# Value bias added by VectorE as it reads the bank, in a fused mLSTM and band-attention layer

**Profiler page.** The page is one execution under the profiler, slowest core; times in us unless marked ns, Lnnn a source line. Parts: engine busy times, 40 slices in busy tenths (PEclk is TensorE's granted clock), DMA queues, the critical chain, the costliest instruction groups (busy, mean ns, idle before and its releaser), DMA issues.

```text
span 1406.3 us, 29640 instructions; the slowest of 8 cores (1396.5 to 1406.3 us)
## 1 busy us (share of the span) xinstructions
PE 1267.4 (90%) x8782; PEld 656.5 (47%) x8782; DVE 845.9 (60%) x1565; ACT 803.1 (57%) x1640; POOL 331.8 (24%) x524
## 2 busy tenths in 40 slices
PE   3768768999989998899989998999979998899996
PEld 2334445455544554445544454445534554445552
DVE  4376554644677466764677576764677466764443
ACT  3666744655546665575756555565746665576430
POOL 5313321244211131112211132112211131112212
PEclk9869988999999999999999999999999999999998
DMA  9986742398763545456453655445453545456471
GB/s 196 215 174 172 159 84 76 86 204 207 200 187 94 181 150 171 130 176 214 136 187 98 193 160 158 135 150 182 128 190 96 181 151 164 137 163 217 142 223 67
DMA packets 125673, 222.69 MB, mean 158 GB/s; under 512 B 22396, under 2 KB 24208, under 8 KB 125264
## 3 DMA queue, kind: packets, MB, share of 16 engines
q1 hardware_dynamic: 104384, 197.18, 45.3%
q0 software_dynamic: 20384, 22.36, 10.8%
q10 hardware_dynamic: 752, 1.27, 0.4%
HBM read 200.79 MB, written 40.17 MB: 171 GB/s over the span
## 4 chain that ended last, share of the span: by engine, by line
PE 71%; DVE 9%; issue 8%; ACT 6%; DMA 4%; POOL 2%; DVEq 0%; SPq 0%; ACTq 0%; POOLq 0%
PE ps_B L692 37%; PE ps_B L864 7%; PE ps_B L704 7%; PE ps_B L876 6%; DVE sb_CA L1252 4%; PE ps_B L789 4%; DMA wscr<-sb_ring 3%; PE ps_B L805 2%; ACT sb_CA L976 2%; PE ps_B L705 1%; ACT sb_TH L1026 1%; DMA sb_xin<-x_p 1%; PE ps_B L683 1%; PE ps_B L715 1%; PE ps_B L676 1%
## 5 line engine op out<-in xcount | busy, mean ns | idle before, releaser
L692 PE MATMUL ps_B<-sb_hT,sb_ring 128*128 128x512 bf16 x2816 | 682.0, 388 | 13.9 <-ACT sb_QR L1001 3.7
L692 PEld LDWEIGHTS ps_B<-sb_hT,sb_ring 128*128 128x128 bf16 x2816 | 264.6, 100 | 301.0 <-issue 50.6
L1101 ACT ACTIVATE sb_PT<-ps_B 128x512 bf16<-128x512 f32 x280 | 167.5, 603 | 83.1 <-PE ps_B L789 82.9
L1252 DVE SCALAR_TENSOR_TENSOR sb_CA<-sb_zr,sb_cpack,sb_CA 128x512 f32<-128x512 bf16 x192 | 147.2, 767 | 22.7 <-ACT sb_mixT L962 4.9
L876 PE MATMUL ps_B<-sb_ring,sb_mixT 128*128 128x512 bf16 x512 | 131.7, 405 | 11.7 <-POOL sb_mixT L1573 8.0
L1573 POOL TENSOR_TENSOR sb_mixT<-sb_scr 128x512 bf16<-128x512 f32 x64 | 86.5, 1351 | 223.6 <-DVE sb_scr L1435 205.4
L1015 ACT ACTIVATE sb_thg<-ps_B,sb_bfm_h 128x512 bf16<-128x512 f32 x120 | 83.2, 694 | 92.6 <-PE ps_B L692 90.4
L704 PE MATMUL ps_B<-sb_ring,sb_hT 128*128 128x512 bf16 x512 | 120.9, 379 | 0.3 <-issue 0.2
L968 ACT ACTIVATE sb_zr<-ps_B,sb_cpack 128x512 bf16<-128x512 f32 x64 | 44.3, 692 | 134.4 <-PE ps_B L692 74.2
L1435 DVE SCALAR_TENSOR_TENSOR sb_scr<-sb_thg,ps_B 128x512 f32<-128x512 bf16 x120 | 81.4, 686 | 61.9 <-PE ps_B L864 52.6
L1260 DVE SCALAR_TENSOR_TENSOR sb_qkT<-sb_TH,sb_CA 128x512 bf16<-128x512 bf16 x64 | 46.9, 733 | 117.1 <-ACT sb_TH L1026 117.0
(11 more groups left out here) (254 smaller groups left out, 1851.5 us busy)
## 6 DMA issues: line engine op xcount, KB each, us to landing
sb_ring<-wscr SPq DMA_DIRECT2D x476, 256.0 KB, 3.3
sb_ring<-w_all POOLq DMA_DIRECT2D x68, 256.0 KB, 8.7
wscr<-sb_ring SPq DMA_DIRECT2D x68, 256.0 KB, 6.6
sb_xin<-x_p SPq DMA_DIRECT2D x30, 512.0 KB, 4.7
sb_ybuf<-x_p SPq DMA_DIRECT2D x56, 256.0 KB, 3.7
y_p<-sb_ybuf SPq DMA_DIRECT2D x56, 256.0 KB, 2.5
v_p<-sb_stage SPq DMA_DIRECT2D x8, 256.0 KB, 2.1
k_p<-sb_KTr POOLq DMA_DIRECT2D x2, 1024.0 KB, 6.0
```

The lines of the kernel that those rows point to most:

```text
L692: i = pe.matmul(bank(s)[:, 0:NT], lhsT=wv[:, kc, :], rhs=hTv[p][:, kc, 0:NT], start=(kc == 0), stop=(kc == 7))
L1101: act.activation(out=PT[:, nb * 512:(nb + 1) * 512], in_=bank(s)[:, :], func=AF.Exp, scale=0.125) \
L1252: dve.scalar_tensor_tensor(out=acc, in0=zr[z][:, jt:jt + 512], scalar=cw[:, ch * 4 + jt:ch * 4 + jt + 1], in1=acc, op0=ALU.mult, op1=ALU.a ...
```

**Starting point.**

- median of 3 runs: 1408.29 us (1407.3 to 1408.3)
- profiled execution: 1407.82 us; span of the slowest core 1406.3 us
- TensorE busy: 1267.4 us (90%)
- VectorE busy: 845.9 us (60%)
- ScalarE busy: 803.1 us (57%)
- GpSimd busy: 331.8 us (24%)
- chain that ended last: PE 71%, DVE 9%, issue 8%, ACT 6%, DMA 4%, POOL 2%

**Reference program.**

```python
def in_projection(x, norm_g, w_in, b_in):
    h = rms_norm(x, norm_g)
    z = jnp.einsum("btd,de->bte", h, w_in) + b_in      # D_IN columns
    ...                                                # mq mk mv mo mz mi mf aq ak av az gm ga
# mLSTM branch: causal conv + silu on mq, mk; chunked recurrence over q, k, mv
# attention branch: per-head rms_norm of aq, ak; band of 512 + 64 keys; values av
def merge_out(x, h_m, mz, h_a, az, gm, ga, w_bm, w_ba, w_out):
    u_m = jnp.einsum("btc,cd->btd", h_m * jax.nn.silu(mz), w_bm)
    u_a = jnp.einsum("btc,cd->btd", h_a * jax.nn.silu(az), w_ba)
    mix = jax.nn.sigmoid(gm) * u_m + jax.nn.sigmoid(ga) * u_a
    return x + jnp.einsum("btd,de->bte", mix, w_out)
```

**Modification.** The bias rows of `mv` and `av` are held on all 128 partitions (`btm`, 128x1024). The ninth matmul and `sel2` are gone; the eighth one closes the group. A new VectorE step `tv`, placed right behind the group, adds the bias as it reads the bank and writes the value tile, and in the last tile of a sequence does so a second time into the staging buffer. ScalarE's copies are gone. The bank is held until `tv`. The mask constant loses a part that was not read.

```diff
@@ bank_uses
-    if kind in ("xb", "gt", "fm", "tm", "gc", ...
+    if kind in ("xb", "gt", "fm", "gc", ...
         return [s]
+    if kind == "tm":
+        return [("tv",) + s[1:]]
@@ plan
+        light += [(at[("tm", i, name, j)] + 0.95, ("tv", i, name, j)) for name in TM for j in range(4)]
+    light += [(at[("tm", 0, name, j)] + 0.97, ("tv", SM, name, j)) for name in TM for j in range(2)]
@@ build_pass
-    ... b_tm = din("b_tm", [2, 512]); sel2_d = din("sel2", [2, 256])
+    ... b_tm = din("b_tm", [128, 1024])
-    vmask_d = din("vmask", [128, 3 * 128])
+    vmask_d = din("vmask", [128, 2 * 128])
-        vmk = sb("vmk", [128, 384], BF16)
-        btm = sb("btm", [2, 512], BF16)
-        sel2 = sb("sel2", [2, 256], BF16)
+        vmk = sb("vmk", [128, 256], BF16)
+        btm = sb("btm", [128, 1024], BF16)
@@ tensor_program, kind == "tm"
-                    W.wait_ge(*C.total("c_small"))
-                        pe.matmul(bank(s)[0:n, :], lhsT=hTv[p][:, kc, c0:c0 + n], rhs=v3(chunk(q), 2)[:, kc % 2, :], start=(kc == 0), stop=False)
-                    pe.matmul(bank(s)[0:n, :], lhsT=sel2[0:2, mi * 128:mi * 128 + n], rhs=btm[0:2, :], start=False, stop=True) \
-                        .then_inc(*tick("p_acc", s, ...))
+                        i = pe.matmul(bank(s)[0:n, :], lhsT=hTv[p][:, kc, c0:c0 + n], rhs=v3(chunk(q), 2)[:, kc % 2, :],
+                                      start=(kc == 0), stop=(kc == 7))
+                    i.then_inc(*tick("p_acc", s, ...))
@@ scalar_program: the branch kind == "tm" is removed
-                        act.activation(out=vav[p][0:n, j, :, 0:128], in_=v3(bank(s)[0:n, :], 4), func=AF.Copy) \
-                            .then_inc(*tick("a_v", (t, j), ends=[room(s)]))
...
-                            act.activation(out=stage[0:n, j % 2 * 512:j % 2 * 512 + 512], in_=bank(s)[0:n, :], func=AF.Copy) \
-                                .then_inc(*tick("a_vo", (t, j), ends=[room(s)]))
@@ vector_program
+                elif kind == "tv":
+                    name, j = s[2], s[3]
+                    f = ("tm",) + key
+                    n, m0 = T.subs[j]["n"], 512 * TM.index(name)
+                    bias = btm[0:n, m0:m0 + 512]
+                    W.wait_ge(*at("p_acc", f)); W.wait_ge(*at("o_set", "all")); W.wait_ge(*C.total("c_small"))
+                    if name == "mv":
...
+                        dve.tensor_tensor(out=vav[p][0:n, j, :, 0:128], in0=v3(bank(f)[0:n, :], 4), in1=v3(bias, 4), op=ALU.add) \
+                            .then_inc(*tick("d_v", (t, j), ends=[room(f)]))
+                    else:
...
+                        i = dve.tensor_tensor(out=vdst, in0=v3(bank(f)[0:n, :], 8), in1=v3(bias, 8), op=ALU.add)
+                        i.then_inc(*tick("d_av", (t, j), ends=[] if T.last else [room(f)]))
+                        if T.last:
...
+                            dve.tensor_tensor(out=stage[0:n, j % 2 * 512:j % 2 * 512 + 512], in0=bank(f)[0:n, :], in1=bias, op=ALU.add) \
+                                .then_inc(*tick("d_vo", (t, j), ends=[room(f)]))
@@ those that read the values wait for d_v, d_av, d_vo where they waited for a_v, a_av, a_vo
```

More of the change, by code:

```diff
@@ L189, in bank_uses @@
         return [("fv",) + s[1:]]
-    if kind in ("xb", "gt", "fm", "tm", "gc", "as", "ac", "at", "mh", "go") or kind == "ft" and s[2][0] == "a":
+    if kind in ("xb", "gt", "fm", "gc", "as", "ac", "at", "mh", "go") or kind == "ft" and s[2][0] == "a":
         return [s]
+    if kind == "tm":
+        return [("tv",) + s[1:]]
     if kind in ("gb", "ass"):
@@ L429, in build_pass @@
     w_all = din("w_all", [68, 128, 1024]); w_g = din("w_g", [128, 288])
-    cpack_d = din("cpack", [128, 160]); b_tm = din("b_tm", [2, 512]); sel2_d = din("sel2", [2, 256])
+    cpack_d = din("cpack", [128, 160]); b_tm = din("b_tm", [128, 1024])
     relb_t = din("relb_t", [128, 8 * 2 * 128])
@@ L562, in build_pass @@
         EBMv = EBM[:].rearrange("p (h j q) -> p h j q", h=8, j=2)
-        vm = v3(vmk[:], 3)
+        vm = v3(vmk[:], 2)
         hTv = {0: v3(hT2[0][:], 8), 1: v3(hT2[1][:], 8), 2: v3(hTs[:], 8)}
@@ L696, in tensor_program @@
                     n, c0 = T.subs[j]["n"], T.subs[j]["c0"]
-                    mi = TM.index(name)
-                    W.wait_ge(*C.total("c_small"))
                     for e in turn(*room(s)):
@@ L703, in tensor_program @@
                         W.wait_ge(*at(*arrival(q)))
-                        pe.matmul(bank(s)[0:n, :], lhsT=hTv[p][:, kc, c0:c0 + n], rhs=v3(chunk(q), 2)[:, kc % 2, :], start=(kc == 0), stop=False)
-                    pe.matmul(bank(s)[0:n, :], lhsT=sel2[0:2, mi * 128:mi * 128 + n], rhs=btm[0:2, :], start=False, stop=True) \
-                        .then_inc(*tick("p_acc", s, ends=[(f"hT{p}", t)] if s == HT_END[t] else []))
+                        i = pe.matmul(bank(s)[0:n, :], lhsT=hTv[p][:, kc, c0:c0 + n], rhs=v3(chunk(q), 2)[:, kc % 2, :],
+                                      start=(kc == 0), stop=(kc == 7))
+                    i.then_inc(*tick("p_acc", s, ends=[(f"hT{p}", t)] if s == HT_END[t] else []))
                 elif kind == "ft" and s[2][0] == "a":
@@ L796, in tensor_program @@
                     nk = len(keyt)
-                    W.wait_ge(*at("d_PT", key)); W.wait_ge(*at("a_av", (t, 3))); W.wait_ge(*at("o_set", "all"))
+                    W.wait_ge(*at("d_PT", key)); W.wait_ge(*at("d_av", (t, 3))); W.wait_ge(*at("o_set", "all"))
                     if nk == 5:
@@ L834, in tensor_program @@
                     j, hg = s[2], s[3]
-                    W.wait_ge(*at("o_PTs", (t, j))); W.wait_ge(*at("o_set", "all")); W.wait_ge(*at("a_av", (t, 1))); W.wait_ge(*at("l_sv", j))
+                    W.wait_ge(*at("o_PTs", (t, j))); W.wait_ge(*at("o_set", "all")); W.wait_ge(*at("d_av", (t, 1))); W.wait_ge(*at("l_sv", j))
                     for e in turn(*room(s)):
@@ L1042, in scalar_program @@
                     act.activation(out=rstd[:, 0:NT], in_=rstd[:, 0:NT], func=AF.Exp, scale=-0.5).then_inc(*tick("a_rstd", key))
[L1043 to L1051, removed]
-                        act.activation(out=vav[p][0:n, j, :, 0:128], in_=v3(bank(s)[0:n, :], 4), func=AF.Copy) \
-                            .then_inc(*tick("a_v", (t, j), ends=[room(s)]))
[L1054 to L1066, removed]
-                            act.activation(out=stage[0:n, j % 2 * 512:j % 2 * 512 + 512], in_=bank(s)[0:n, :], func=AF.Copy) \
-                                .then_inc(*tick("a_vo", (t, j), ends=[room(s)]))
-                        else:
-                            act.activation(out=vdst, in_=v3(bank(s)[0:n, :], 8), func=AF.Copy) \
-                                .then_inc(*tick("a_av", (t, j), ends=[room(s)]))
                 elif kind == "ma":
@@ L1130, in vector_program @@
                                           in0=relt[:, k * 1024:(k + 1) * 1024].rearrange("p (h j q) -> p h j q", h=4, j=2),
-                                          in1=bc(vm[:, 1:3, :], [128, 4, 2, 128], 1), op=ALU.mult).then_inc(*tick("d_eb", k))
+                                          in1=bc(vm, [128, 4, 2, 128], 1), op=ALU.mult).then_inc(*tick("d_eb", k))
                     continue
@@ L1333, in vector_program @@
                                                  in1=rstd[:, 0:NT], op0=ALU.mult, op1=ALU.mult).then_inc(*tick("d_k", (t, c4), ends=done))
+                elif kind == "tv":
[5 more added lines that the diff above has]
+                    if name == "mv":
+                        if not sm:
+                            for e in turn(f"va{p}_{j}", t):
+                                W.wait_ge(*e)
+                        dve.tensor_tensor(out=vav[p][0:n, j, :, 0:128], in0=v3(bank(f)[0:n, :], 4), in1=v3(bias, 4), op=ALU.add) \
+                            .then_inc(*tick("d_v", (t, j), ends=[room(f)]))
+                    else:
+                        if sm:
+                            vdst = Vn[0:n, j, :, 0:64]
+                        else:
+                            if t > 0:
+                                W.wait_ge(*at("p_o", (t - 1, 3, 1)))
+                            if t == 1:
+                                W.wait_ge(*at("p_o", (SM, 1, 1)))
+                            vdst = Vv[0:n, T.slot, j, :, 0:64]
+                        i = dve.tensor_tensor(out=vdst, in0=v3(bank(f)[0:n, :], 8), in1=v3(bias, 8), op=ALU.add)
+                        i.then_inc(*tick("d_av", (t, j), ends=[] if T.last else [room(f)]))
+                        if T.last:
+                            for e in turn(f"st{j % 2}", s):
+                                W.wait_ge(*e)
+                            dve.tensor_tensor(out=stage[0:n, j % 2 * 512:j % 2 * 512 + 512], in0=bank(f)[0:n, :], in1=bias, op=ALU.add) \
+                                .then_inc(*tick("d_vo", (t, j), ends=[room(f)]))
                 elif kind == "mb":
@@ L1461, in pool_program @@
                     if q == 2:
```

(16 more changed lines are left out.)

**After the run.** Run time went up by 0.59%.

| | before | after |
|---|---|---|
| median | 1408.78 us | 1416.82 us |
| ratio of times | | 1.0059 (95% interval 1.0041 to 1.0076) |
| profiled execution | 1407.82 us | 1419.81 us |
| mean granted TensorE clock, by core | 0.961 to 0.966 | 0.949 to 0.956 |
| matmuls on TensorE | 8782 | 8714 |

Ratios, and times in us worked out from them, leave out runs that fell into a slower state of the chip, as one of the six of the kernel before did. The whole interval lies above 1, so the loss is small and clear of noise.

What follows compares the result with a forecast made beforehand. The prediction took TensorE to bound the kernel where the change acts. From 1408.3 us it took 21.8 and 3 for the bias matmuls, added 5 for waits and 2.2 for the fill: about 1391 us, range 1383 to 1401.

Steps and rivals of the forecast that it cites:

- the only bound of the value stretch: Around the fourth tile's values the chain of waits is TensorE alone: 1.73 us per value group, 0.32 us per bias matmul.
- the 25 us of the sum: Removing 68 bias matmuls gains 21.8 us of the chain plus about 3 us on groups behind: 25 us at most.
- The removal: 68 bias matmuls leave TensorE's chain: 21.8 us gained, plus about 3 us for some half of the groups behind.
- The waits on VectorE: TensorE waiting on VectorE's in-order queue, for banks freed later and the recurrence's masked scores made later: 5 us charged.
- The price of the bias matmul: In the value stretches, 0.32 us each in the chain, plus up to 0.10 us for some half of the groups behind.
- VectorE's additions: In the value stretches, 78 evictions moved from ScalarE at about 651 ns each: 51 us more for VectorE.
- some 60% busy: VectorE's load before the change, rising to about 80% in the value stretches.
- near full in the fourth and eighth tiles: VectorE, at about 80% in the value stretches after the change, comes near full in these two tiles.
- a way to the other side: VectorE delays banks and recurrence operands 0.7 us in most of 32 subtiles; about 25 us new waits, 1411 us; slower 0.08.
- The larger bias row: In the fill, 512 KB of f32 bias on full DMA engines costs 2.5 us; the smaller mask returns 0.3.

**Why the prediction was wrong.**

In this part tiles are numbered from 0, and the value stretch of a tile is where its value groups alternate with the query groups (first half) and the key groups (second half). The gate columns are eight small matmuls at the end of the first half.

**The main cause.** The prediction took TensorE to be the only bound of the value stretch, because the chain of waits there was TensorE alone, and so counted the time of each bias matmul as time of the kernel. That step failed. A chain names the engine that is last, not by how much. VectorE's queue stood just behind it: in the first half of the stretch it ran some 11 us with no pause behind another engine, and the gate columns wait, by way of ScalarE, for a gates' step in that queue. With the bias matmuls left out and nothing else changed the kernel took 0.9958 of its time, 5.9 us less, not the 25 us of the sum: TensorE came 1.7 us earlier to the gate columns of a tile, where it had had 0.8 us to spare, and waited the other 0.9 us, 5.7 us in all.

With half of the query scalings (VectorE's multiplications of the normalised queries) taken off VectorE as well it took 0.9886, against 0.997 for those scalings left out alone: 11.8 us, and that wait fell to 1.4 us. The changed kernel with half of the scalings left out took 0.9936, 17.3 us less than the changed kernel, where the same omission gave the kernel before 4.2 us. So the work in VectorE's in-order queue in the value stretches held back a good part of the saving, and the additions on top of it turned the rest into a loss. It isn't shown to hold back all of it: with half the scalings left out the removal was still worth 11.8 us and not 28.

**The sum, term by term.** The removal was put at 24.8 us gained and measured 5.9. The waits on VectorE were put at 5 us; the additions by VectorE instead of copies by ScalarE, at the same place and with the same order of banks, cost 12.0 us (1.0059 against 0.9974). The place and the order of banks had no term and measured 2.2 us, which is within the noise. Together that is 8.3 us, the measured loss.

**The price of the bias matmul: right, if low.** The prediction had 0.32 us each, plus up to 0.10 us for half of the groups behind. Where no wait follows, the next group starts 0.41 to 0.42 us earlier. 68 of them would be 28 us. In tiles 1 to 7 the second half of each value stretch won its 0.41 us nearly four times; the first half won them and gave them back at the gate columns.

**VectorE's additions: sized right, placed wrong.** It forecast 651 ns each and 51 us in all; one takes 690 ns and VectorE's busy time rose by 43.8 us. The 651 ns was a mean over two sizes; the full size took 679 ns. The Trainium skill, page "VectorE: DVE Perf Modes", section "Why PSUM operands drop a tier", says that an fp32 operand in PSUM keeps VectorE at its plain rate. The trace agrees: 690 ns for 512 elements a partition from PSUM, while a multiplication of 1024 bf16 elements in SBUF takes 684 ns in the median. What failed here is the term of 5 us for waits on VectorE. The prediction started from some 60% busy, the mean of the run, but in the first half of the fourth tile's stretch the kernel before had VectorE busy for 12.31 of 16.50 us, 75% (core 3; busy us of PE, PEld, DVE, ACT, POOL, then clock, DMA share, GB/s):

```profile
583.50:600.00 16.50, 16.50 (x91) 7.53 (x89) 12.31 (x20) 10.24 (x18) 2.62 (x4) 1.00 0.18 49
```

The prediction did call VectorE near full in the fourth and eighth tiles, and had a way to the other side, 1411 us by some 25 us of new waits on VectorE, at a chance of 0.08. The outcome, 1417 us, is near it, but by another sum: 12.0 us from the additions, and a saving that had mostly not shown before they were there.

**The clock, left out.** A wait can cost more than its length. Mean time at half clock rose from 105 to 133 us a core, and with the bias matmuls left out alone to 126 us. In that kernel, gaps of 0.89 and 0.34 us were followed by eight matmuls in 3.39 us instead of 1.89, at a granted clock of 0.55, for the most part at its lower level of 1.2 GHz. Behind such gaps the half clock came in 25 of 36 cases. The Trainium skill, page "TensorE: Matmul & The Clock Gate", Part 1, says "the default state is throttled, and activity releases the throttle". The trace agrees in that the slow stretches lie behind idle ones: in the changed kernel the second value group of the small tile (the decode tokens) ran at 3.57 us for eight matmuls behind 3.93 us of idle time.

**The order of banks, left out.** Holding the value banks longer gave 284 of 1427 bank uses another step to follow. In the first tile the fourth value group, the second of the small tile, then waits 3.9 us for the bank of the first query group, which VectorE reads late; in the old list it followed the first value group, which ScalarE had copied, and did not wait; TensorE's wait, 2.9 us for a copy of ScalarE's, came one step later. With ScalarE doing the copies at the new place and in the new order that wait was there too, 4.0 us, and the first tile lost 5.1 us; with the old place and order it lost none. What releases the wait is the reading of the query bank, which had not moved, so this wait comes from the order; which part of the rest is the place and which the banks no run separates. Putting the old order of banks back under VectorE's additions made it 1.0292.

**The larger bias row: not seen.** The prediction charged 2.2 us to the fill for 512 KB of bias. From the first heavy group to the first query group the kernel after took 1.0 us less, and the kernel with ScalarE's copies and the same larger row 0.1 us more than before. DMA was as busy as before, as the window of 0 to 60 us shows (busy us of each engine, clock, DMA share, GB/s; core 5 after):

```profile
0.00:60.00 60.00, 36.37 (x288) 19.04 (x288) 25.27 (x38) 30.35 (x59) 28.79 (x71) 1.00 1.01 213
```

**What to carry to other kernels.**

Before moving work onto an engine or taking it off the one that the chain names, look at the next engine's timeline in that same stretch: if it has no idle time, the saving can stop at its queue, as here, where 28 us of removed matmuls gave 5.9. A busy share over the whole run (60% here) says nothing of a 12 us stretch in which an in-order queue is full. If an eviction changes engine in a kernel with a planned list of PSUM banks, plan the banks anew, then look at who follows whom; and reckon with the half clock that may follow a new wait of TensorE.

**What the runs showed of the hardware that was not expected.**

- A bias matmul with two rows of weights costs 0.42 us between eight-matmul groups, where a full 128-row matmul of the same width takes 0.22 us: 0.32 us itself and 0.10 us on its neighbour.
- With the bias matmuls left out, an idle gap of TensorE of 0.89 to 1.17 us, mostly with one of 0.25 to 0.34 us behind it, stood ahead of one heavy group in each of tiles 2 to 7 (counted from 0). In 25 of 36 cases the group then ran partly at half clock and took up to 1.7 us longer, more than the gaps themselves; in 11 it did not.
